# Expert down weights loaded as two neighbouring rows per partition, with transposes of column step two

## The diff under test

The down chunk is read so that partition p holds rows 2p and 2p + 1 of the expert's down matrix: 8192 neighbouring bytes in DRAM per partition. Index k of the chunk then stands for the rows of parity k, and the transposes of `Hm` take the columns of that parity. The down product's code stays as it was.

```diff
                     else:
-                        src = exp_w_down[l, bass.ds(e, 1)].rearrange("e (k p) n -> p (e k) n", p=P)
+                        src = exp_w_down[l, bass.ds(e, 1)].rearrange("e (p k) n -> p (e k) n", p=P)
                         dst = W[:, slot, :].rearrange("p (k n) -> p k n", k=2)
...
                     for k in range(2):
-                        last = nc.tensor.transpose(PS[:, 2, k * P:(k + 1) * P], Hm[:, s, k * P:(k + 1) * P], ident[:, :])
+                        last = nc.tensor.transpose(PS[:, 2, k * P:(k + 1) * P], Hm[:, s, :].rearrange("q (f k) -> q k f", k=2)[:, k, :],
+                                                   ident[:, :])
                     last.then_inc(s_ht[l], 1)
```

## The computation

```python
def expert_block(args):
    tok, e = args
    xb = xt[tok]
    h = jax.nn.silu(xb @ w_gate[e]) * (xb @ w_up[e])
    return h @ w_down[e]          # w_gate, w_up: 1024 x 256; w_down: 256 x 1024, float32

y = lax.map(expert_block, (row_tok.reshape(n_blocks, MOE_ROWS), blk_exp))
y = y.reshape(P, D) * row_gate[:, None]
routed = jax.ops.segment_sum(y, row_tok, num_segments=T)
```

## The kernel as it stood

| | |
|---|---|
| timed, median of 3 | 2428.64 us (2427.01 to 2435.04) |
| profiled execution | 2417.91 us, span 2416.2 us |
| TensorE (PE) busy | 2266.3 us, 94% of the span |
| VectorE (DVE) busy | 1599.7 us, 66% |
| ScalarE (ACT) busy | 1086.3 us, 45% |
| mean DMA rate | 245 GB/s over the span |

### Profiler output for the unedited kernel

The page is one execution under the profiler, slowest core; times in us unless marked ns, Lnnn a source line. Parts: engine busy times, 40 slices in busy tenths (PEclk is TensorE's granted clock), DMA queues, the critical chain, the costliest instruction groups (busy, mean ns, idle before and its releaser), DMA issues.

```text
span 2416.2 us, 32999 instructions
## 1 busy us (share of the span) xinstructions
PE 2266.3 (94%) x9437; PEld 1610.9 (67%) x9437; DVE 1599.7 (66%) x1753; ACT 1086.3 (45%) x1253; POOL 681.8 (28%) x704
## 2 busy tenths in 40 slices
PE   7949989999999999959999999998999999999994
PEld 4413557777766667649988888655777777776672
DVE  4874667777767767552377878556677777776675
ACT  3652145555555555422243334213555555555551
POOL 3970123334433333300000000003233443434341
PEclk9969899999999999979999999989999999999997
DMA  6210379999999999743322222334999999999994
GB/s 222 70 35 0 131 245 367 374 375 375 369 354 357 355 349 369 239 135 96 95 70 77 82 73 59 105 122 155 366 360 372 367 371 362 361 377 354 361 370 136
DMA packets 195965, 592.57 MB, mean 245 GB/s; under 512 B 25357, under 2 KB 95093, under 8 KB 160580
## 3 DMA queue, kind: packets, MB, share of 16 engines
q1 hardware_dynamic: 163796, 517.79, 57.2%
q0 software_dynamic: 32112, 74.05, 12.6%
HBM read 579.16 MB, written 51.38 MB: 261 GB/s over the span
## 4 chain that ended last, share of the span: by engine, by line
PE 83%; DMA 5%; DVE 2%; issue 1%; ACT 1%; SPq 0%; POOLq 0%; POOL 0%; DVEq 0%; ACTq 0%
PE PS L1449 29%; PE PS L1470 19%; PE PS L1609 11%; PE PS L1542 6%; PE PS L1436 5%; PE PS L1331 4%; DMA W<-in_exp_w_down 3%; PE PS L1370 2%; PE PS L1390 1%; PE PS L1458 1%; PE PS L1650 1%; PE PS L1625 1%; PE PS L1397 1%; DMA acc<-BIG,IDXS 1%; PE PS L1350 1%
## 5 line engine op out<-in xcount | busy, mean ns | idle before, releaser
L1050 DVE TENSOR_TENSOR WL<-W,WH 128x2048 fp32r<-128x2048 f32 x276 | 621.6, 2293 | 199.8 <-ACT WH L702 187.0
L702 ACT ACTIVATE WH<-W 128x2048 fp32r<-128x2048 f32 x276 | 512.4, 1907 | 18.0 <-DVE IDX L1028 12.9
L1470 PE MATMUL PS<-W,BIG 128*128 128x512 f32 x1104 | 498.4, 594 | 8.4 <-issue 3.8
L1449 PE MATMUL PS<-WH,XH 128*128 128x512 f32 x1104 | 442.9, 401 | 10.1 <-issue 6.5
L1449 PE MATMUL PS<-WH,XL 128*128 128x512 f32 x1104 | 432.0, 391 | 0.0
L1449 PE MATMUL PS<-WL,XH 128*128 128x512 f32 x1104 | 429.3, 389 | 0.0
L594 POOL DMA_INDIRECT acc<-BIG,IDXS x138 | 259.2, 1879 | 445.9 <-issue 358.2
L1470 PEld LDWEIGHTS PS<-W,BIG 128*128 128x128 f32 x1104 | 199.2, 190 | 209.8 <-issue 203.5
L712 ACT ACTIVATE BIG<-PS 128x512 f32<-128x512 f32 x138 | 82.5, 598 | 359.2 <-PE PS L1470 351.7
L1449 PEld LDWEIGHTS PS<-WH,XH 128*128 128x128 f32 x1104 | 207.5, 188 | 50.1 <-issue 8.1
L1449 PEld LDWEIGHTS PS<-WH,XL 128*128 128x128 f32 x1104 | 207.1, 188 | 45.1
(11 more groups left out here) (241 smaller groups left out, 2938.2 us busy)
## 6 DMA issues: line engine op xcount, KB each, us to landing
W<-in_exp_w_gate SPq DMA_DIRECT2D x138, 1024.0 KB
W<-in_exp_w_up SPq DMA_DIRECT2D x138, 1024.0 KB
W<-in_exp_w_down SPq DMA_DIRECT2D x138, 1024.0 KB
RAW<-in_w_kv SPq DMA_DIRECT2D x48, 512.0 KB, 3.8
RAW<-in_attn_w_q SPq DMA_DIRECT2D x24, 512.0 KB, 3.8
W<-in_conv_w_in SPq DMA_DIRECT2D x8, 1024.0 KB, 11.4
acc<-BIG SPq DMA_DIRECT2D x9, 512.0 KB, 3.7
W<-in_conv_w_out SPq DMA_DIRECT2D x4, 1024.0 KB, 6.5
```

What stands on the lines that cost most here:

```text
L702: A(WH[:, s, c, :], W[:, 3 - 3 * s + c, :], ACT.Copy).then_inc(s_wh[l], 1)
L1050: v.tensor_tensor(WL[s][:, c, :], W[:, 3 - 3 * s + c, :], WH[:, s, c, :].bitcast(F32), ALU.subtract).then_inc(s_wl[l], 1)
L1449: last = mm(PS[:, 3 + s, :].rearrange("p (a b) -> p a b", a=2), a, w, start=(k == 0 and i == 0), stop=(k == KT - 1 and i == 2))
L1470: last = mm(PS[:, 5 + h, :], HTm[:, s, k * P:(k + 1) * P], wd[:, k, h * 512:(h + 1) * 512], start=(k == 0), stop=(k == 1))
```

## A guess before measuring

The prediction took TensorE to bound the kernel, with DMA engines nearly as full, so only TensorE's idle time could be won: 2428.6 - 5.5 = 2423 us, 8 times in 10 between 2411 and 2431.

## On the chip

New time over old: 0.9955, so close to no change.

| | before | after |
|---|---|---|
| timed, median | 2429.05 us (2425.57 to 2435.04, 8 runs) | 2419.69 us (2410.48 to 2425.54, 8 runs) |
| ratio | | 0.9955, 95% interval 0.9937 to 0.9973 |
| profiled execution | 2417.91 us, span 2416.2 us | 2414.89 us, span 2413.2 us |

The change makes the kernel faster: the medians differ by 9.4 us, the means by 11.0 us, which is the ratio of 0.9955. The two profiled executions differ by only 3.0 us; the one of before is shorter than any timed run of that kernel, the one of after lies within its timed range.

A forecast was written before the change was run, and what follows sets the result against it.

The forecast's parts named there:

- What bounds the kernel: In both expert stages TensorE is busy nearly throughout, 10.01 us per block; DMA engines nearly as full, share about 1.01.
- The size of the gain: Over both expert stages, most of TensorE's 6.1 us idle time goes: 2428.6 - 5.5 = 2423 us.
- that possibility: Timed runs are 11 us longer than the profiled one; if that is similar stalling, the gain can reach 15 us.
- 5.8 us in 11 waits for the down weights: TensorE's waits for down weights, as seen by its loads; most of this time should go.
- TensorE's own work should not grow: The two changed transposes cost no more: column step of eight takes 0.13 us each, against 0.38 for two with step one.
- The way to the other side: 8 KB down loads land later or delay gate and up loads: 0.1 us more in 138 blocks, 14 us, 2442 us.

## Looking back

### Why the prediction was right in its range and wrong in two terms

The main cause of the gain of 9.4 us is the longer runs of the down loads. One packet of 8 KB takes 309 ns where two of 4 KB take 318, so each down load needs 0.07 us less of the DMA engines (0.09 us by the sum over all packets, 1381.2 against 1368.7 us), and in the late part of both expert stages TensorE was running at the pace of those engines. With only the load changed and the transposes left as before, the kernel took 2418.3 us against 2429.8 (ratio 0.995, interval 0.993 to 0.997), the whole gain. With the whole change but with the down rows fetched in runs of 4 KB it took 2429.1 us (ratio 1.0003, interval 0.9985 to 1.0021), none of it. That the length of the runs brings the gain is shown by these two; that it does so through 0.07 to 0.09 us per load is worked out from the traces, where 138 x 0.09 = 12.5 us is of the size of the gain.

- **What bounds the kernel.** The prediction said that TensorE and the DMA engines nearly meet, and that only idle time of TensorE can be won. Right: with half of the down bytes left out, no block stalled and the time fell to 2409.9 us. What it did not see is that the two limits follow each other in time. In the kernel before, a down chunk lands about 6 us ahead of its product at the start of a stage. This room shrinks by 0.18 us per block in the first stage, and after about 32 blocks the loads set the pace. A small saving per load therefore puts off the moment when the room is gone, and then counts in each later block. The room did last longer (5.4 us instead of 0.9 at 650 to 750 us), partly because it was also larger from the start of the stage, by 2.5 us, which the saving per load does not explain.
- **The size of the gain.** The prediction took 5.5 of the 6.1 us of idle time in the profile's stretches and forecast 2423 us, a gain of 5.6. Measured was 2419.7 us, 9.4 us less than before. That is inside its range of 2411 to 2431, but a kernel that had not changed at all would have been inside it too. The term that was too small is the sum of stalls. By the starts of the blocks it is 10.6 us in the profiled execution, more than the idle share of the stretches shows (the ends of matmuls are modelled, which probably hides part). In the timed runs it is an estimated 19.9 us, if all that the run without half of the down bytes gave back was stalls. The prediction named that possibility (timed runs 11 us longer than the profiled one) and left it out of its sum. Its support for the term, 5.8 us in 11 waits for the down weights, was misread: 3.5 us in 6 waits are idle time before weight loads and 2.3 us in 5 before matmuls, two views of the same engine and not one sum. In the profiled executions the stages together became 5.6 us shorter, the very gain forecast, but by luck: 9.1 us fewer stalls less the cost of a longer step that the prediction put at nothing. It gave 0.53 to a time within 0.3% and 0.40 to faster; the ratio is 0.9955, with an interval that ends at 0.9973.
- **TensorE's own work should not grow.** This step failed. It rested on matmul rows: eight transposes that read with a column step of eight in 1.04 us, 0.13 each, against 0.38 us for the two with a step of one. Each of these times ends with the full 0.27 us of its last matmul, so the shares per transpose cannot be compared, and the weight loads were not looked at. The transposed tile is the operand loaded as weights, and for the two transposes changed here that load went from 140 to 196 ns. The first gate and up matmul behind them then starts 8 ns later, and over the first ten the delay grows by another 18 ns, so a block took 10.033 us instead of 10.007. With the transposes alone changed, the period was the same 10.033 us and the kernel took 2429.4 us, ratio 0.9995: no loss that could be measured. The Trainium skill, SBUF — State Buffer, section "Door 1: The DMA port swizzle (why `[64,N]` ≈ `[32,N]`)", says that fp32 can be read with a step up to 4 elements at full bandwidth; here the measurement differs for these weight loads with a step of two, 196 against 140 ns. It is not the step alone that sets such a time, as the down product's weight loads take 190 ns with a step of one.
- **The way to the other side.** The prediction feared that loads of 8 KB land later or hold up the queue. It did not happen. The room of the down loads grew in every stretch of the first stage, from 6.4 to 8.9 us at its start and from 0.6 to 3.4 at its end.
- **What is left.** The run without half of the down bytes took 2409.9 us (4 runs) and the load alone 2418.3, so by an estimate some 8.5 us of stalls remain in timed runs with 8 KB loads. The longer step is worth up to 3.6 us over 138 blocks, and the times cannot show how much of that is paid: load alone 0.995, whole change 0.9955, with intervals that overlap.

The Trainium skill, DMA: Bandwidth & Descriptors, section "Why small descriptors are slow (HBM only)", names a fixed overhead per packet, with 27% as its example for 256 bytes. This case's traces agree that there is a fixed part, and show it still at 4 KB, 9 of 159 ns or 6%. Halving the number of such packets paid here because the DMA engines were at their limit late in both expert stages.

### What to carry to other kernels

Where busy shares of TensorE and DMA both stand near 1, follow the room between landing and use from block to block: if it shrinks, DMA time saved per block becomes run time once the room is gone, and a slightly longer step of the compute engine costs little there: 0.026 us per block did not show in the time here. Value such a change on the timed runs, not on the stalls of one profiled execution, and read the weight load rows of a transpose when its step changes, as the transposed tile may be the operand that is loaded.

### What the hardware showed that was not expected

- The median packet time in SyncE's queue is 27, 47, 84, 159 and 309 ns for 512 bytes to 8 KB, about 37.5 ns per KB and a fixed 9 ns. Packets of 4 bytes take 9 ns.
- The weight load of the transposed 128 x 128 float32 tile takes 196 ns with a column step of two and 140 with a step of one, while other float32 weight loads of that size take 190 ns with a step of one. Why the 140 ns is so short was not tried. The next gate and up matmuls start 18 ns later in sum, spread over the first ten, though their own operands are unchanged; the reason was not tried.
- The same kernel with the same work loses 10.6 us to late loads in its profiled execution and, if all that the run with half of the down bytes gave back was stalls, about 20 us in its timed ones. Why the profiled one loses less stays open.
